# A two-layer hybrid decoder step: each attention product with V issued whole, sample by sample and group by group

## The chip, the core and the metric

The kernel runs on one core of a Trainium2 chip. Its metric is the device time of one execution in microseconds (us), here the median of three runs. The profile is that of one execution, as the hardware profiler recorded it; "PE" is TensorE's matmul side and "PEld" its weight loads, DVE is VectorE, ACT ScalarE, POOL GpSimd.

## What is computed

One inference step of two layers: layer 0 has indexed sparse attention, layer 1 a causal pooling mixer, each followed by a squared-ReLU MLP. There are 1024 new prompt positions and 8 sample sequences of 4 new tokens with 512 cached positions each. The change touches the attention of layer 0, for the prompt and for the samples. Shortened to that:

```python
def dsa_block(qb, qib, wib, posb, keys, vals, kidx, k_sel):
    ...
    _, idx = lax.top_k(score, k_sel)                 # the indexer picks 256 positions (129 for samples)
    ...
    s = jnp.einsum('nqgrd,nqkgd->nqgrk', q, k_g) * (HEAD_DIM ** -0.5)
    s = jnp.where(valid, s, -jnp.inf)
    p = jax.nn.softmax(s, axis=-1)
    o = jnp.einsum('nqgrk,nqkgd->nqgrd', p, v_g)     # the product with V
```

There are 8 query heads of 128 columns and 2 key/value heads, so 4 query heads (a group) share one. The kernel does not gather: it masks the positions that were not picked with a large negative number.

## The kernel before

All is float32 (the large projections in three float32r products). The program is a row of blocks; every engine has its own instruction stream in each, written out by hand, with counting semaphores between them. No scheduler moves anything: each engine does its work in the order in which the loops write it. Between two blocks all engines meet.

**The sample attention** (its last part is the block from L1642). Probabilities of four samples at a time (G = 0 and 1) lie in `ssm`. The steps n = 0 to 7 of PE's loop end with `turn_probs(g)` at n = 4, 5 (five transposes, which ScalarE copies to `pts`), `pv(0)` at n = 6 and `pv(1)` at n = 7, and behind the loop `turn_results(0)` and `turn_results(1)`. `pv(G)` multiplies, for the four samples j of the group, the probabilities (32 columns: 8 heads x 4 tokens) with the four cached pages of V and with the four new rows `vn`. The result of sample j goes to the partitions 32j to 32j+31 of bank G. The page n is the outer loop, the sample j the inner one. ScalarE then copies the bank to `srows`, PE transposes it, and VectorE makes 8 copies per group into `qt`, the last work of the block.

**The prompt attention** (the block of L1785 and on). The 8 tiles t of 128 queries have 8 heads h each: 64 steps, n = 8t + h. For each of them:

- PE: `qk(n)`, 128 queries against 128(t+1) keys, into one of two pairs of PSUM banks. It waits until VectorE has done with step n-2.
- VectorE: adds the mask and takes the maximum (L1908), scales it (L1911), and takes the reciprocal of the sum for the step before (L1882). Between the steps of tiles 2 to 6 it also does one of seven pieces of the mask of tile t+1 (L1616 to L1632); the piece of the fifth head is a scan.
- ScalarE: exp with its sum (L1864) for step n, and then the copies (L1855) of the transposed probabilities of step n-3, in this order.
- POOL: multiplies the probabilities with the reciprocal (L1875).
- PE: `turn(n)`, t+1 transposes of the probabilities, `AHEAD` = 3 steps later. They fill the banks 6 and 7 in turn, four transposes a bank; a bank is filled again once ScalarE has copied it.
- PE: `pv(m, part)`: for group m (m = 2t + g, the heads 4m to 4m+3) t+1 matmuls of 128x512 over the positions. They are cut into four parts, one behind the turn of each of the steps 4m+7 to 4m+10 (`PV_AFTER` = 7). VectorE copies the result to `qt` (L1887) behind its step 4m+11.

PE's loop is this:

```python
for n in range(N + PV_AFTER):
    if n < N:
        qk(n)
    if 0 <= n - AHEAD < N:
        turn(n - AHEAD)
    if n >= PV_AFTER:
        pv(*divmod(n - PV_AFTER, GROUP))
```

Of the kernel before, what the change touches and what calls it, by code (L numbers as in the profile page):

```python
# [16 lines left out]
NB = 8  # L17
DT = 4
PAST = 512
PAGE = 128  # L20
PAGES = PAST // PAGE
HEADS = 8
HD = 128
KV = 2
GROUP = HEADS // KV
# [4 lines left out]
QW, KW, IW = HEADS * HD, KV * HD, IH * ID  # L30
# [33 lines left out]
AHEAD = 3  # L64
# [79 lines left out]
def hybrid_step(nc, x_prompt, x_sample, cache_k, cache_v, cache_kidx, state_pool, page_table, c_prompt, c_sample,  # L144
# [3 lines left out]
    with ctx:  # L148
# [140 lines left out]
        vpg = [vpg8[:, b] for b in range(NB)]  # L289
# [4 lines left out]
        vn = put("vn", [DT, NB, KW])  # L294
        mks = put("mks", [P, 2, SL])
        pts = put("pts", [P, 2, PAGES + 1, P])
# [10 lines left out]
        def bank(i):  # L307
            return pair[i // 2][:, i % 2, :]
# [51 lines left out]
        vpg_in = [sem(f"vpg_in{i}") for i in range(NB)]  # L360
# [5 lines left out]
        spt_t, spt_done, spv_done = sem("spt_t"), sem("spt_done"), sem("spv_done")  # L366
# [4 lines left out]
        p_t, p_copied, pv_ready, pv_empty = sem("p_t"), sem("p_copied"), sem("pv_ready"), sem("pv_empty")  # L371
# [1270 lines left out]
        with nc.Block() as block:  # L1642
# [5 lines left out]
            @block.tensor  # L1648
            def _(pe):
                def turn(n):  # L1650
                    pe.wait_ge(mod_row, m0 + n + 1)
                    mod_turns(pe, bank(6 + n % 2)[:, 256:512], mrow1[:, n % 2, :])

                def step(n):
                    weights = mod1_landed(pe, M_PROJ + M_INDEX + M_SELECT + n)
                    if n >= 2:
                        pe.wait_ge(mod_done, m0 + n - 1)
                    mod_product(pe, bank(6 + n % 2), weights)
                    if n >= 1:
                        turn(n - 1)  # L1660

                def mask(g):

                    if g == 0:
                        pe.wait_ge(smask_done, 1)
                    else:
                        pe.wait_ge(mk_done, 1)
                    rb = cst[0:NS, C_RB + P * g:C_RB + P * (g + 1)]
                    pe.matmul(pair[0][:, 0, :], rb, scs[:, 0:PAST], start=True, stop=True)
                    pe.matmul(pair[0][:, 1, 0:DT], rb, scs[:, PAST:SL], start=True, stop=True).then_inc(mk_mm, 1)  # L1670

                def turn_probs(g):

                    pe.wait_ge(sp_done, g + 1)
                    for n in range(PAGES):
                        pe.transpose(bank(2 + 2 * g)[:, n * P:(n + 1) * P], ssm[:, g, n * P:(n + 1) * P], ident)
                    pe.transpose(bank(3 + 2 * g)[0:DT, 0:P], ssm[:, g, PAST:SL], ident).then_inc(spt_t, 1)

                def pv(G):

                    if G == 0:
                        pe.wait_ge(mk_done, 2)
                        pe.wait_ge(vn_in, 16)
                    for j in range(4):
                        pe.wait_ge(vpg_in[4 * G + j], 16 * PAGES)
                    pe.wait_ge(spt_done, 2 * G + 2)
                    for n in range(PAGES):
                        for j in range(4):
                            r = slice(32 * j, 32 * j + 32)
                            pe.matmul(bank(G)[r, 0:KW], pts[:, G, n, r], vpg[4 * G + j][:, n, :], start=(n == 0),  # L1690
                                      stop=False)
                    for j in range(4):
                        r = slice(32 * j, 32 * j + 32)
                        pe.matmul(bank(G)[r, 0:KW], pts[0:DT, G, PAGES, r], vn[:, 4 * G + j, :], start=False,
                                  stop=True).then_inc(spv_done, 1)

                def turn_results(G):
                    pe.wait_ge(srows_done, G + 1)
                    pe.wait_ge(mod_done, m0 + M_REST)
                    for g in range(KV):  # L1700
                        ins = pe.transpose(bank(6 + G)[:, g * P:(g + 1) * P], srows[:, G, g * P:(g + 1) * P], ident)
                    ins.then_inc(sres_t, 1)

                for n in range(6 + 2):
                    if n < M_REST:
                        step(n)
                    elif n == M_REST:
                        turn(n - 1)
                    if n in (1, 2):
                        mask(n - 1)  # L1710
                    if n in (4, 5):
                        turn_probs(n - 4)
                    if n >= 6:
                        pv(n - 6)
                for G in range(2):
                    turn_results(G)

            @block.scalar
            def _(act):
# [65 lines left out]

        qk_list = [(t, h) for t in range(TILES) for h in range(HEADS)]
        turn_list = [(t, h, a) for t, h in qk_list for a in range((t + 4) // 4)]
        PV_AFTER = AHEAD + GROUP
        with nc.Block() as block:
            @block.sync  # L1790
            def _(sp):
# [4 lines left out]
            def turns_of(n):  # L1796
                return [(m, a) for m, (t, h, a) in enumerate(turn_list) if (t, h) == qk_list[n]]

            @block.tensor
            def _(pe):  # L1800
# [19 lines left out]
                                               ss[:, n % SR, j * P:(j + 1) * P], ident)  # L1820
                        ins.then_inc(p_t, 1)

                def pv(m, part):

                    t, g = divmod(m, KV)
                    if part == 0:
                        pe.wait_ge(p_copied, turns_of(GROUP * m + GROUP - 1)[-1][0] + 1)
                        if m >= 2:
                            pe.wait_ge(pv_empty, m - 1)
                    for j in range(part * (t + 1) // GROUP, (part + 1) * (t + 1) // GROUP):  # L1830
                        ins = pe.matmul(bank(m % 2), vr[:, j, g * P:(g + 1) * P], pt[m % 2][:, j, :], start=(j == 0),
                                        stop=(j == t))
                    if part == GROUP - 1:
                        ins.then_inc(pv_ready, 1)

                N = len(qk_list)
                for n in range(N + PV_AFTER):
                    if n < N:
                        qk(n)
                    if 0 <= n - AHEAD < N:  # L1840
                        turn(n - AHEAD)
                    if n >= PV_AFTER:
                        pv(*divmod(n - PV_AFTER, GROUP))

            @block.scalar
            def _(act):
# [32 lines left out]
            def _(dve):  # L1879
# [1 line left out]
                    dve.wait_ge(exp_done, n + 1)  # L1881
                    dve.reciprocal(small[:, 12 + n % SR:13 + n % SR], small[:, 8 + n % SR:9 + n % SR]).then_inc(rec_done, 1)  # L1882

                def take_pv(m):
                    t, g = divmod(m, KV)
                    dve.wait_ge(pv_ready, m + 1)
                    dve.tensor_copy(qt[:, GROUP * g:GROUP * (g + 1), t * P:(t + 1) * P],  # L1887
                                    bank(m % 2).rearrange("p (r c) -> p r c", r=GROUP)).then_inc(pv_empty, 1)
# [2 lines left out]
                chain(dve, dve.memset(causal[:, 0:P], 0.0), "v", vchain)  # L1891
                chain(dve, dve.tensor_copy(causal[:, P:2 * P], cst[:, C_CM:C_CM + P]), "v", vchain)
                N = len(qk_list)
                for n in range(N + PV_AFTER + 1):
                    if n < N:
                        t, h = qk_list[n]
                        L = P * (t + 1)
# [14 lines left out]
                                          ALU.mult).then_inc(neg_done, 1)  # L1912
                    if 1 <= n <= N:
                        recip(n - 1)
                    if n >= PV_AFTER + GROUP and (n - PV_AFTER) % GROUP == 0:
                        take_pv((n - PV_AFTER) // GROUP - 1)

# [597 lines left out]
```

## Times and profile before

| | |
|---|---|
| median of 3 runs | 2383.11 us (2382.59 to 2388.89) |
| the profiled execution's own time | 2383.11 us |
| its span, first to last instruction | 2381.4 us |
| mean granted TensorE clock | 0.972 |
| PE busy | 2237.2 us (94%) in 13854 instructions |
| VectorE busy | 1011.1 us (42%) |
| ScalarE busy | 777.1 us (33%) |
| GpSimd busy | 633.9 us (27%) |

The span is the time from the first to the last instruction of the program; the run's own time has 1.7 us more around it. Busy shares are averages over stages with different limits, so what one stage is worth is read from its own stretch of the trace. The granted clock is TensorE's: 1.00 is 2.4 GHz and 0.50 is 1.2 GHz. A float32 matmul stands in the records as two passes, each with its own weight load. Passes are pipelined, so the times of two of them may overlap although they go through the array one behind the other.

### The profile page before, as it was taken

How to read it: one execution, taken by the hardware profiler on the slowest of the kernel's cores; microseconds unless marked ns; L12 is line 12 of the kernel's file. 1: busy time of each engine (PE TensorE's matmuls, PEld its weight loads, DVE VectorE, ACT ScalarE, POOL GpSimd, SP SyncE). 2: the span in 40 equal slices, each digit the busy share in tenths (PEclk: the TensorE clock that was granted, in tenths of full speed). 3: DMA queues.
4: the chain of work that ended last, by engine and by line, in shares of the span. 5: the costliest groups of instructions: out<-in, count | busy, mean ns of one | idle time of the engine just before them, and what ended most of it. 6: DMA issues, size and time to landing. Idle time of an engine off the chain costs nothing. (4 is left out here: it accounts for less than half of the span.)

```text
span 2381.4 us, 37312 instructions
## 1 busy us (share of the span) xinstructions
PE 2237.2 (94%) x13854; PEld 2058.8 (86%) x13854; DVE 1011.1 (42%) x2500; ACT 777.1 (33%) x1410; POOL 633.9 (27%) x387
## 2 busy tenths in 40 slices
PE   5998899589989999999999999889999999999997
PEld 4885488345578999999999999878999999999996
DVE  2425788776435433233233233456332332332335
ACT  4204577655534312212212212444112122122123
POOL 4110111257736222222222222441222222222223
PEclk8998999789999999999999999999999999999999
DMA  8454464400033111111111112101111111111111
GB/s 307 133 169 139 143 212 145 141 19 1 1 126 88 45 54 45 44 44 45 52 44 44 44 45 73 35 13 35 52 45 44 44 49 48 44 44 44 49 39 73
DMA packets 208671, 170.31 MB, mean 72 GB/s; under 512 B 14478, under 2 KB 202110, under 8 KB 208566
## 3 DMA queue, kind: packets, MB, share of 16 engines
q1 hardware_dynamic: 201917, 154.64, 20.9%
q10 hardware_dynamic: 4160, 8.65, 1.0%
q0 software_dynamic: 2496, 5.77, 0.9%
q8 instruction: 56, 0.92, 0.2%
q14 instruction: 42, 0.34, 0.0%
HBM read 155.85 MB, written 11.64 MB: 70 GB/s over the span
## 5 line engine op out<-in xcount | busy, mean ns | idle before, releaser
L523 PE MATMUL pair<-hhi,whi 128*128 128x352 f32 x2184 | 717.1, 328 | 33.3 <-DVE hlo L724 8.8
L524 PE MATMUL pair<-hlo,whi 128*128 128x352 f32 x2184 | 705.6, 323 | 0.0
L525 PE MATMUL pair<-hhi,wlo 128*128 128x352 f32 x2184 | 705.4, 323 | 0.0
L2137 POOL TENSOR_TENSOR wlo<-wraw,whi 128x1024 fp32r<-128x1024 f32 x127 | 304.6, 2399 | 1145.9 <-ACT whi L2087 1144.7
L523 PE MATMUL pair<-hidh,whi 128*128 128x352 f32 x1536 | 495.9, 323 | 0.0
L524 PE MATMUL pair<-hidl,whi 128*128 128x352 f32 x1536 | 493.1, 321 | 0.0
L525 PE MATMUL pair<-hidh,wlo 128*128 128x352 f32 x1536 | 492.6, 321 | 0.0
L535 DVE SCALAR_TENSOR_TENSOR x<-pair,mod,x 128x352 f32<-128x352 f32 (+1 forms) x432 | 247.3, 572 | 515.5 <-PE pair L525 514.5
L523 PEld LDWEIGHTS pair<-hhi,whi 128*128 128x128 f32 x2184 | 413.1, 189 | 44.4 <-issue 24.1
L524 PEld LDWEIGHTS pair<-hlo,whi 128*128 128x128 f32 x2184 | 414.1, 190 | 0.4
L525 PEld LDWEIGHTS pair<-hhi,wlo 128*128 128x128 f32 x2184 | 412.6, 189 | 0.5
L2087 ACT ACTIVATE whi<-wraw 128x1024 fp32r<-128x1024 f32 x126 | 132.6, 1053 | 609.6 <-PE pair L525 609.6
L2189 DVE TENSOR_TENSOR squ<-relu 128x352 f32<-128x352 f32 x192 | 101.5, 529 | 496.7 <-ACT relu L2095 496.6
L524 PEld LDWEIGHTS pair<-hidl,whi 128*128 128x128 f32 x1536 | 288.9, 188 | 0.0
L523 PEld LDWEIGHTS pair<-hidh,whi 128*128 128x128 f32 x1536 | 288.7, 188 | 0.0
L525 PEld LDWEIGHTS pair<-hidh,wlo 128*128 128x128 f32 x1536 | 288.1, 188 | 0.0
L2095 ACT ACTIVATE relu<-pair 128x352 f32<-128x352 f32 x192 | 89.0, 464 | 472.0 <-PE pair L525 472.0
L493 POOL TENSOR_TENSOR wlo<-wraw,whi 128x1024 fp32r<-128x1024 f32 x36 | 88.9, 2472 | 280.6 <-ACT whi L489 280.6
L1875 POOL TENSOR_SCALAR ss<-ss,small 128x128 f32<-128x128 f32 (+7 forms) x64 | 118.4, 1853 | 82.3 <-DVE small L1882 81.8
L2193 DVE TENSOR_TENSOR hidl<-squ,hidh 128x352 fp32r<-128x352 f32 x192 | 100.8, 525 | 21.1 <-DVE squ L2189 1.9
L2097 ACT ACTIVATE hidh<-relu 128x352 fp32r<-128x352 f32 x192 | 95.8, 499 | 6.1
L1451 ACT ACTIVATE junk_a<-score,cand 128x1024 f32<-128x1024 f32 (+2 forms) x93 | 83.9, 902 | 42.5 <-DVE cand L1532 30.7
(276 smaller groups left out, 1968.6 us busy)
## 6 DMA issues: line engine op xcount, KB each, us to landing
wraw<-in_w_up_dram SPq DMA_DIRECT2D x64, 512.0 KB, 3.9
wraw<-in_w_down_dram SPq DMA_DIRECT2D x64, 512.0 KB, 3.4
mraw_i<-in_w_mod_dram SPq DMA_DIRECT2D x20, 1024.0 KB, 7.1
mraw_q<-in_w_mod_dram SPq DMA_DIRECT2D x12, 1024.0 KB, 5.1
mraw<-in_w_mod_dram SPq DMA_DIRECT2D x8, 1024.0 KB, 9.1
wraw<-in_dsa_w_in_dram SPq DMA_DIRECT2D x16, 512.0 KB, 6.0
mraw_w<-in_w_mod_dram SPq DMA_DIRECT2D x8, 1024.0 KB, 5.2
wraw<-in_dsa_w_o_dram SPq DMA_DIRECT2D x16, 512.0 KB, 4.0
```

Source lines behind the costliest of these rows:

```text
L493: pool.tensor_tensor(wlo[:, slot, :], wraw[:, slot, :], whi[:, slot, :], ALU.subtract).then_inc(lo_ready, 1)
L523: pe.matmul(out, a, hi[:, kr, r], start=(n == 0), stop=False)
L524: pe.matmul(out, a, lo[:, kr, r], start=False, stop=False)
L525: last = pe.matmul(out, b, hi[:, kr, r], start=False, stop=(n == len(ks) - 1))
L535: ins = dve.scalar_tensor_tensor(out=xs, in0=ps[:, 0:n], scalar=mod[:, layer, gate + d, 0:1], in1=xs, op0=ALU.mult, op1=ALU.add)
L1875: pool.tensor_scalar(ss[:, n % SR, 0:L], ss[:, n % SR, 0:L], small[:, 12 + n % SR:13 + n % SR], None, ALU.mult).then_inc(prob_done, 1)
L2087: act.activation(whi[:, slot(k), :], wraw[:, slot(k), :], ACT.Copy).then_inc(hi_ready, 1)
L2095: act.activation(relu[:, p % 3, :], up_bank(f, c, first)[:, 0:CW], ACT.Relu).then_inc(up_empty, 1)
L2097: act.activation(hidh[:, f, c * CW:(c + 1) * CW], relu[:, p % 3, :], ACT.Square).then_inc(square_done, 1)
L2137: pool.tensor_tensor(wlo[:, slot(k), :], wraw[:, slot(k), :], whi[:, slot(k), :], ALU.subtract).then_inc(lo_ready, 1)
L2189: dve.tensor_tensor(squ[:, p % 3, :], relu[:, p % 3, :], relu[:, p % 3, :], ALU.mult).then_inc(hid_square, 1)
L2193: dve.tensor_tensor(hidl[:, f, c * CW:(c + 1) * CW], squ[:, p % 3, :], hidh[:, f, c * CW:(c + 1) * CW], ALU.subtract).then_inc(hid_ready, 1)
```

## The change

In the sample attention `pv` now takes one sample b = 4G + j at a time: its four pages and its new rows stand in a row on one strip of 32 partitions, and then comes the next sample. It waits for the pages of its own sample alone. PE's loop has eight such steps, and `turn_results(0)` stands behind `pv(5)`.

In the prompt attention `pv` is no longer cut: the t+1 matmuls of group m stand together behind the turn of step 4m+7, where the first part stood. VectorE's copy of the result comes behind its step 4m+9 instead of 4m+11. The order of the other instructions on every engine is as before.

```diff
-                def pv(G):
-
-                    if G == 0:
+                def pv(b):
+                    G, j = divmod(b, 4)
+                    if b == 0:
                         pe.wait_ge(mk_done, 2)
                         pe.wait_ge(vn_in, 16)
-                    for j in range(4):
-                        pe.wait_ge(vpg_in[4 * G + j], 16 * PAGES)
+                    pe.wait_ge(vpg_in[b], 16 * PAGES)
                     pe.wait_ge(spt_done, 2 * G + 2)
+
+                    r = slice(32 * j, 32 * j + 32)
                     for n in range(PAGES):
-                        for j in range(4):
-                            r = slice(32 * j, 32 * j + 32)
-                            pe.matmul(bank(G)[r, 0:KW], pts[:, G, n, r], vpg[4 * G + j][:, n, :], start=(n == 0),
-                                      stop=False)
-                    for j in range(4):
-                        r = slice(32 * j, 32 * j + 32)
-                        pe.matmul(bank(G)[r, 0:KW], pts[0:DT, G, PAGES, r], vn[:, 4 * G + j, :], start=False,
-                                  stop=True).then_inc(spv_done, 1)
+                        pe.matmul(bank(G)[r, 0:KW], pts[:, G, n, r], vpg[b][:, n, :], start=(n == 0), stop=False)
+                    pe.matmul(bank(G)[r, 0:KW], pts[0:DT, G, PAGES, r], vn[:, b, :], start=False,
+                              stop=True).then_inc(spv_done, 1)
...
-                for n in range(6 + 2):
+                for n in range(6 + NB):
...
-                    if n >= 6:
+                    if 6 <= n < 6 + NB:
                         pv(n - 6)
-                for G in range(2):
-                    turn_results(G)
+                    if n == 6 + 5:
+                        turn_results(0)
+                turn_results(1)
...
-                def pv(m, part):
-
-                    t, g = divmod(m, KV)
-                    if part == 0:
-                        pe.wait_ge(p_copied, turns_of(GROUP * m + GROUP - 1)[-1][0] + 1)
-                        if m >= 2:
-                            pe.wait_ge(pv_empty, m - 1)
-                    for j in range(part * (t + 1) // GROUP, (part + 1) * (t + 1) // GROUP):
+                def pv(n):
+                    t, h = qk_list[n]
+                    g = h // GROUP
+                    m = 2 * t + g
+                    pe.wait_ge(p_copied, turns_of(n)[-1][0] + 1)
+                    if m >= 2:
+                        pe.wait_ge(pv_empty, m - 1)
+                    for j in range(t + 1):
                         ins = pe.matmul(bank(m % 2), vr[:, j, g * P:(g + 1) * P], pt[m % 2][:, j, :], start=(j == 0),
                                         stop=(j == t))
-                    if part == GROUP - 1:
-                        ins.then_inc(pv_ready, 1)
+                    ins.then_inc(pv_ready, 1)
 
                 N = len(qk_list)
-                for n in range(N + PV_AFTER):
+                for n in range(N + AHEAD + 1):
                     if n < N:
                         qk(n)
                     if 0 <= n - AHEAD < N:
                         turn(n - AHEAD)
-                    if n >= PV_AFTER:
-                        pv(*divmod(n - PV_AFTER, GROUP))
+                    if n > AHEAD and (n - AHEAD) % GROUP == 0:
+                        pv(n - AHEAD - 1)
...
-                    if n >= PV_AFTER + GROUP and (n - PV_AFTER) % GROUP == 0:
-                        take_pv((n - PV_AFTER) // GROUP - 1)
+                    if n >= AHEAD + 3 and (n - AHEAD - 2) % GROUP == 0:
+                        take_pv(n - AHEAD - 3)
```

Two places show what moved on PE. The first is the end of the sample attention. `vpg` are the pages of V, `vn` the new rows, `pts` the transposed probabilities; L1701, in the changed kernel L1697, are the transposes of the results.

```order
-L1690 MATMUL pair<-vpg_140,pts 32x256 x16
-L1694 MATMUL pair<-vn,pts 32x256 x4
-L1690 MATMUL pair<-vpg_140,pts 32x256 x16
-L1694 MATMUL pair<-vn,pts 32x256 x4
-L1701 MATMUL pair<-cst,srows 128x128 x4
+L1689 MATMUL pair<-vpg_140,pts 32x256 x4
+L1690 MATMUL pair<-vn,pts 32x256
+L1689 MATMUL pair<-vpg_140,pts 32x256 x4
+L1690 MATMUL pair<-vn,pts 32x256
```

The sixteen matmuls of four samples on pages, which went round the four strips, have become four for one sample and then its new rows; this pair of rows stands there eight times, with two transposes behind the sixth and two behind the eighth.

The second place is PE in tile t = 4 of the prompt attention (queries against 640 keys). L1808 is QK, L1819 the turn, L1831 the product with V. Before:

```order
L1831 MATMUL pair<-pt_149,vr 128x512
L1808 MATMUL pair<-kt,qt 128x512
L1808 MATMUL pair<-kt,qt 128x128
L1819 MATMUL pair<-cst,ss 128x128 x5
L1831 MATMUL pair<-pt_149,vr 128x512
L1808 MATMUL pair<-kt,qt 128x512
L1808 MATMUL pair<-kt,qt 128x128
L1819 MATMUL pair<-cst,ss 128x128 x5
L1831 MATMUL pair<-pt_149,vr 128x512
```

In the changed kernel, where the lines are L1804, L1815 and L1827:

```order
L1827 MATMUL pair<-pt_149,vr 128x512 x4
L1804 MATMUL pair<-kt,qt 128x512
L1804 MATMUL pair<-kt,qt 128x128
L1815 MATMUL pair<-cst,ss 128x128 x5
L1804 MATMUL pair<-kt,qt 128x512
L1804 MATMUL pair<-kt,qt 128x128
L1815 MATMUL pair<-cst,ss 128x128 x5
L1804 MATMUL pair<-kt,qt 128x512
L1804 MATMUL pair<-kt,qt 128x128
L1815 MATMUL pair<-cst,ss 128x128 x5
```

Before, one or two matmuls with V stand between every turn and the next QK. Now all of a group stand in one place, and three steps have none.

## Rows read from the trace of the kernel before

**Rows 1.** Busy time in two stretches of the prompt attention; columns in the header.
```profile
core 0: us, PE busy (x) PEld busy (x) DVE busy (x) ACT busy (x) POOL busy (x), PEclk, DMA share, GB/s
540.00:560.00 20.00, 18.62 (x79) 10.98 (x78) 14.29 (x39) 11.72 (x29) 15.71 (x8) 1.00 0.00 0
625.00:650.00 25.00, 24.23 (x97) 13.41 (x96) 9.95 (x27) 13.61 (x25) 17.17 (x8) 1.00 0.00 1
```

**Rows 2.** Timeline, end of the sample attention: start us, us, engine, line, what, count.
```profile
484.02 2.60 PE L1690 MATMUL pair<-vpg,pts 128*32 128x256 f32 x32
...
486.55 0.63 PE L1694 MATMUL pair<-vn,pts 4*32 4x256 f32 x8
...
487.12 1.94 PE L1690 MATMUL pair<-vpg,pts 128*32 128x256 f32 x32
...
489.55 0.44 PE L1701 MATMUL pair<-cst,srows 128*128 128x128 f32 x2
...
490.09 1.39 DVE L1782 COPY qt<-pair 128x16 f32<-128x16 f32 x16 [3.30 <-PE pair L1701]
...
490.20 0.44 PE L1701 MATMUL pair<-cst,srows 128*128 128x128 f32 x2 [0.21 <-ACT srows L1731]
```

**Rows 3.** Timeline of the keys' product of the samples, one strip a time.
```profile
428.80 2.88 PE L1420 MATMUL pair<-kts,qps 128*32 128x512 f32 x4
...
446.67 1.90 PE L1420 MATMUL pair<-kts,qps 128*32 128x512 f32 x4
...
447.13 0.11 PEld L1420 LDWEIGHTS pair<-kts,qps 128*32 128x32 f32 x1 [0.32 <-issue]
```

**Rows 4.** Timeline, the last products with V of the prompt.
```profile
654.96 8.75 PE L1831 MATMUL pair<-pt,vr 128*128 128x512 f32 x20
```

**Rows 5.** Timeline in tile t = 4 of the prompt attention.
```profile
549.45 0.82 DVE L1908 CUSTOM_DVE_ANT_0 ss<-pair,score 128x640 f32<-128x640 f32 x1
...
552.05 0.74 PE L1819 MATMUL pair<-cst,ss 128*128 128x128 f32 x5 [0.94 <-ACT pt L1855]
...
554.57 0.71 PE L1819 MATMUL pair<-cst,ss 128*128 128x128 f32 x5
...
555.11 1.02 PE L1831 MATMUL pair<-pt,vr 128*128 128x512 f32 x2
...
555.97 1.24 PE L1808 MATMUL pair<-kt,qt 128*128 128x512 f32 x4
...
557.35 0.82 DVE L1908 CUSTOM_DVE_ANT_0 ss<-pair,score 128x640 f32<-128x640 f32 x1 [0.94 <-DVE score L1632]
```

**Rows 6.** Timeline, VectorE's first L1908 of the tiles t = 4, 5, 6, 7.
```profile
538.61 0.82 DVE L1908 CUSTOM_DVE_ANT_0 ss<-pair,score 128x640 f32<-128x640 f32 x1 [0.73 <-PE pair L1808]
...
560.39 0.96 DVE L1908 CUSTOM_DVE_ANT_0 ss<-pair,score 128x768 f32<-128x768 f32 x1 [1.36 <-PE pair L1808]
...
586.59 1.09 DVE L1908 CUSTOM_DVE_ANT_0 ss<-pair,score 128x896 f32<-128x896 f32 x1 [1.11 <-PE pair L1808]
...
616.41 1.22 DVE L1908 CUSTOM_DVE_ANT_0 ss<-pair,score 128x1024 f32<-128x1024 f32 x1 [1.30 <-PE pair L1808]
```

**Rows 7.** Timeline in tile t = 6.
```profile
602.64 1.09 DVE L1908 CUSTOM_DVE_ANT_0 ss<-pair,score 128x896 f32<-128x896 f32 x1
...
605.72 0.95 PE L1819 MATMUL pair<-cst,ss 128*128 128x128 f32 x7 [0.46 <-ACT pt L1855]
...
606.51 1.02 PE L1831 MATMUL pair<-pt,vr 128*128 128x512 f32 x2
...
607.37 1.67 PE L1808 MATMUL pair<-kt,qt 128*128 128x512 f32 x4
...
609.17 1.09 DVE L1908 CUSTOM_DVE_ANT_0 ss<-pair,score 128x896 f32<-128x896 f32 x1 [1.29 <-PE pair L1808]
```

**Rows 8.** Busy time and granted clock (PEclk) in stretches of the sample attention; columns as above.
```profile
427.40:430.80 3.40, 3.40 (x10) 1.61 (x10) 2.08 (x8) 2.38 (x7) 1.63 (x3) 0.50 0.72 212
430.80:464.90 34.10, 21.02 (x110) 9.93 (x108) 29.61 (x101) 26.65 (x57) 10.38 (x19) 1.00 0.53 155
464.90:485.40 20.50, 13.76 (x74) 8.29 (x78) 13.95 (x39) 4.39 (x9) 0.00 (x0) 0.50 0.01 2
```

More of the change, by code:

```diff
@@ L1787, in hybrid_step @@
         turn_list = [(t, h, a) for t, h in qk_list for a in range((t + 4) // 4)]
-        PV_AFTER = AHEAD + GROUP
         with nc.Block() as block:
@@ L1882, in recip, with take_pv @@
                     dve.reciprocal(small[:, 12 + n % SR:13 + n % SR], small[:, 8 + n % SR:9 + n % SR]).then_inc(rec_done, 1)
-                def take_pv(m):
-                    t, g = divmod(m, KV)
+                def take_pv(n):
+                    t, h = qk_list[n]
+                    g = h // GROUP
+                    m = 2 * t + g
                     dve.wait_ge(pv_ready, m + 1)
@@ L1893, in _ @@
                 N = len(qk_list)
-                for n in range(N + PV_AFTER + 1):
+                for n in range(N + AHEAD + 3):
                     if n < N:
```

## The prediction, made before the changed kernel ran

> **What bounds the kernel now.** I read the times and the page first: the profiled execution spans 2381.4 us and is the run of 2383.11 us, which is also the median, so 1.7 us lie around the span and a change in the span can be put straight on the median. The chain of waits that ended last names only the final normalisation and says nothing of this place, so I went to the two stretches that the change touches: the sample attention near 484 to 492 us, and the prompt attention from 492 to 664 us.
>
> In the second, PE is busy 24.2 of 25 us late, and 18.6 of 20 us in the middle [rows 1]: PE is the bound, with short waits in between. In the first, PE is the only engine at work: VectorE waits 3.30 us for the last transposes and then copies for 1.39 us [rows 2], and the block ends. What PE gains or loses there goes to the end of the kernel in full.
>
> **Change 1, the sample product with V (pages).** Each of the 20 matmuls of a group G is two passes in the records (32 and 8 of them for 16 and 4 matmuls [rows 2]). Today j is the inner loop, so four passes in a row write four different 32-partition strips of the bank. The records show that these four run together: 32 passes of about 0.38 us each fit in 1.94 us, and from the first pass of the second group (487.12) to the transposes behind it (489.55) are 2.43 us for ten rounds of four, the two changes of shape between 128-row and 4-row passes included [rows 2]. Serial, 32 passes at a round each could not fit.
>
> After the change n is the inner loop: five matmuls, ten passes, all on one strip, and then the next strip. Passes on one strip follow each other and do not overlap: the keys' product L1420 has that form today, four passes of 512 columns in 1.90 us, a weight load of 0.11 us behind 0.32 us without one, so one each 0.43 us [rows 3], and 256 columns at half of that are the 0.216 us of a round here (1.94 less 0.38, over seven, is 0.22). So a batch costs ten rounds alone, 2.43 us, and eight batches 19.4 us in place of 2 x 2.43 = 4.9: **+14.6 us**. The results of G = 0 are now turned between batches 5 and 6: two transposes, 0.44 us [rows 2], on PE's path: +0.4. At the tail nothing comes back: the 16 copies today end at 491.48, the last transposes about 490.6 and half the copies 0.7 later, 491.3 at best, so at most 0.15. What waits on the semaphores (probabilities, pages of V) had landed for both groups (the DMA share from 464.9 to 485.4 us is 0.01 [rows 8]), so the waits moved into each batch hold nothing; no DMA and no semaphore count moves. I take +15.0, with 14 as the lower end (if the changes of shape cost nothing more with one strip).
>
> The Trainium skill ("TensorEngine Tiling (Array Packing)", Tiling Modes, Key Properties) says that a change of tiling mode drains TensorE; here there are 16 such changes in place of 4. The trace agrees mildly: the distance from the 128-row passes to the 4-row ones is already inside the 2.43 us. By a full drain of the 0.38 us of one pass it would be under 1 us more.
>
> **Change 2, the prompt product with V.** The matmuls are the same (t+1 per group of four heads, m = 0 to 15), two passes of 0.43 us each: 20 passes take 8.75 us at the end [rows 4]. Today they are cut in four parts, at steps 4m+7 to 4m+10; afterwards all stand at step 4m+7 (a burst), and VectorE's copy out comes at step 4m+9 instead of 4m+11. PE's work is unchanged. What changes is the cover: in today's steps each part lies between a turn and the next QK, and gives the other engines time. Afterwards three steps have only QK and turn, and are shorter than the chain beside them.
>
> That chain is: turn(n-3) needs its PSUM bank, which ScalarE empties for head n-4, queued behind exp(n-1), which needs the masked maximum (L1908) of n-1, which needs QK(n-1). It is in today's trace: L1908 starts at 549.45 and takes 0.82, and the turn starts at 552.05, ended by ScalarE's pt, so from L1908's end to the turn E = 1.78 us [rows 5]. With names for t = 4 from the same rows: R = 0.82 (L1908), turn 0.54 (554.57 to 555.11), QK to its L1908 1.38 (555.97 to 557.35).
>
> Start the count at L1908 of the first head after a burst. Turn two steps on waits until R + E = 2.60; then turn 0.54 and QK 1.38, and L1908 of the third head starts at 4.52. The turn just before the next burst waits for that head: 4.52 + 2.60 = 7.12. Then turn 0.54, the burst, QK 1.38 to the next first L1908. So half a tile costs 2 x (R + E + turn + QK) + burst = 9.04 + burst. The bursts inside t = 4 are four and five matmuls (8 and 10 passes, 3.44 and 4.30): 12.48 + 13.34, and 0.2 as the last QK is a t = 5 one: 26.0 us. Today the tile takes 560.39 - 538.61 = 21.8 [rows 6]: **+4.3**. VectorE's mask steps and the L1887 copy, which now falls between the second and third L1908, take nearly as long as PE's path there, so I count them as covered; if they are not, some 0.1 to 0.3 a half more.
>
> For t = 6: R 1.09, E = 605.72 - 603.73 = 1.99, turn 0.79, QK 1.80 [rows 7]: 11.34 + 5.16 and 11.34 + 6.02, and 0.2: 34.1 against 616.41 - 586.59 = 29.8 [rows 6]: +4.3. For t = 5, between them, 4. For t = 2 and 3 a head has one bank, so the turn has more room, but the burst itself waits for the copies of head n-4, behind exp(n-1): three L1908 in a row and one E, which I estimate at the same 4 each, half of it at t = 1, and 0.5 at t = 0. At t = 7 the two chains come again (about +3.5), but the parts of m = 12 that today are left when it begins (three of four, 5.25 matmuls, 4.5 us) are already done: -1. Sum 0.5 + 2 + 4 + 4 + 4.3 + 4 + 4.3 - 1 = **+22 us**. Bounds: below 0, or a few us of gain, if the two QK banks and four score buffers cover everything; above 28, if each of the 12 waits between t = 1 and t = 6 also takes the second bank's copy, 0.5 us.
>
> **Sum.** 2383.1 + 15.0 + 22 = **2420 us**, 1.5% slower. A measurement of this kernel can tell about 0.3%, 7 us, from no change.
>
> **Rivals.**
> *The bursts are absorbed.* PE is the bound, its work is the same, and the burst also hides VectorE's long scan at the fifth head of each tile. Against it: the turn that waits today with parts in between [rows 5]. Change 2 then costs 0 and the time is 2383 + 15 = 2398. Chance 0.17, with small costs up to 8 us in it.
> *The slow clock holds through change 1.* From 464.9 to 485.4 us PE has 0.5 of its clock (1.2 GHz) [rows 8]; it rises within the first group. If narrow passes one at a time do not bring it up, a round is 0.43 us, a batch 4.3, eight of them 34.6 in place of 5.5: +29, total 2434. Against it: from 427.4 to 430.8 PE was busy throughout, more than half of it with the narrow serial L1420, and at 430.8 the clock went to 1.00 and stayed while such passes went on [rows 8]. The Trainium skill ("TensorE: Matmul & The Clock Gate", Part 1) says that it is PE's busy-ness that releases the throttle, and by that rule the trace agrees. Chance 0.12.
> *Weight loads come out from behind the passes.* With successive passes on one strip, 80 loads of 0.11 us [rows 3] would add 8.8: 2429. The Trainium skill (the same page, Part 3, What overlaps and what doesn't) says that a load overlaps running matmuls only where its row group differs, and speaks for this. The rows speak against it: L1420's passes keep their 0.43 us with a load for each. Chance 0.03.
> *Not slower at all.* The waits of the prompt attention vanish: At t = 4 the eight QKs take 8 x 1.07 = 8.6 us (2.5 passes of 0.43 each), the turns 4.0, the eight matmuls of the parts 6.9, together 19.5 of the tile's 21.8 us [rows 5, 6]. These 2.3 us of waits, seven times at most 16, are what the bursts could give back if they let the other engines run far enough ahead to feed the three short steps. To come within 0.3% of today change 2 has to give back 8 us, and for 2383 all 15. The scan is the one thing I see released, and the two QK banks let VectorE run only two heads ahead. Chance 0.03.
>
> **How the numbers follow.** The forecast has 0.58, with its own range 2411 to 2428. With absorbed bursts 0.17, slow clock 0.12, exposed loads 0.03, not slower 0.03, and 0.07 for longer chains than the sum, beyond 2428. A range of 2400 to 2434 leaves out most of the first rival's 2398 and the ends: about 2 in 10. Faster by over 0.3% 0.01, within it 0.02, slower 0.97.
>
> **What would show it.** Change 1: the narrow L1689 passes 0.216 us apart, not in fours, about 2.4 us a batch; the sample product from 484 to 504 us; the first L1804 near 507. Change 2: eight to sixteen L1827 passes in a row once in four heads; behind them, turns (L1815) that wait for ScalarE's pt two and four steps on; from the first L1908 of a tile to that of the next 26 us at t = 4 and 34 at t = 6. It is wrong if t = 4 to 6 keep 22, 26 and 30 us (absorbed), or if the batches take over 4 us (clock), or 3.3 (loads).

## The result, and the profile after

The changed kernel takes 2426.49 us (median of 4 runs, 2425.33 to 2427.43), the kernel before beside it on the same chip 2386.0 us (4 runs, 2382.59 to 2393.71). The ratio is 1.017, with a 95% interval of 1.0154 to 1.0185: 40.5 us slower. The prediction was 2420 us, with a range of 2400 to 2434.

The profiled execution spans 2425.0 us against 2381.4. I cut both at the same marks: the first pass of the samples' product with V, the first QK of the prompt, and the last pass of the prompt's product with V.

| stretch | before | after | difference |
|---|---|---|---|
| up to the samples' product with V | 484.0 | 486.0 | +2.0 |
| from it to the first QK of the prompt | 7.8 | 22.5 | +14.8 |
| from there to the last pass with V | 171.3 | 195.4 | +24.0 |
| the rest | 1718.3 | 1721.1 | +2.8 |

The first and last rows hold no changed instruction. Over the 14 profiled kernels of this study, which alter neither, the first mark lies anywhere between 481.4 and 487.2 us and the rest between 1718.2 and 1725.3, so I count these 4.8 us as scatter. The second row lies between 7.8 and 8.8 us in the six profiles that leave the samples alone (mean 8.5), and between 22.2 and 22.5 in the three with this change (mean 22.4). The kernel before shows the lowest of its six values, so its +14.8 holds up to 0.8 us of scatter; the means differ by 13.9.

The samples' product of the changed kernel, in the timeline (start us, us, engine, line, what, count):

```profile
486.04 2.90 PE L1689 MATMUL pair<-vpg,pts 128*32 128x256 f32 x8
488.87 0.61 PE L1690 MATMUL pair<-vn,pts 4*32 4x256 f32 x2
489.42 1.91 PE L1689 MATMUL pair<-vpg,pts 128*32 128x256 f32 x8
491.26 0.61 PE L1690 MATMUL pair<-vn,pts 4*32 4x256 f32 x2
491.81 1.92 PE L1689 MATMUL pair<-vpg,pts 128*32 128x256 f32 x8
...
501.36 0.44 PE L1697 MATMUL pair<-cst,srows 128*128 128x128 f32 x2
...
507.05 0.44 PE L1697 MATMUL pair<-cst,srows 128*128 128x128 f32 x2 [0.47 <-ACT srows L1728]
508.57 1.19 PE L1804 MATMUL pair<-kt,qt 128*128 128x128 f32 x4 [1.08 <-PEq L1642]
```

Against [rows 2]: a group of x32 in 1.94 us has become four groups of x8 in 1.91 us each. The eight passes of one sample take as long as the 32 of four samples did. From one batch to the next there are 2.39 us (489.42 to 491.81).

Busy time of the same stretch, of the start of the prompt attention, and of tile t = 4 (columns: stretch, its length, each engine's busy time and count, then the granted clock, the DMA share and GB/s):

```profile
488.00:508.50 20.50, 19.02 (x80) 7.29 (x78) 2.22 (x19) 0.77 (x2) 0.00 (x0) 1.00 0.00 0
508.57:518.80 10.23, 9.64 (x29) 6.64 (x30) 5.15 (x37) 4.79 (x22) 4.25 (x8) 0.50 0.37 105
568.21:593.57 25.36, 21.86 (x89) 12.54 (x88) 15.48 (x43) 12.06 (x29) 17.93 (x8) 1.00 0.00 0
```

Tile t = 4 before:

```profile
538.61:560.39 21.78, 20.40 (x87) 12.10 (x86) 15.65 (x43) 12.06 (x29) 16.64 (x9) 1.00 0.00 0
```

From 488.0 on TensorE's granted clock is 1.00, its full level (2.4 GHz), through the serial passes. In tile 4 PE is idle for 3.5 us where it was idle for 1.4, and it has one matmul with V more to do: a burst of four and one of five, where the parts were eight. That matmul (two passes, 0.86 us) comes earlier and is missing in tile 7. By the cut in `pv(m, part)` the same holds in tiles 0, 1, 2, 5 and 6, and tile 7 has six fewer. One half of tile t = 4 shows the holes:

```profile
575.00 0.33 PE L1815 MATMUL pair<-cst,ss 128*128 128x128 f32 x1 [1.13 <-ACT pt L1850]
...
575.17 3.61 PE L1827 MATMUL pair<-pt,vr 128*128 128x512 f32 x8
...
578.61 1.24 PE L1804 MATMUL pair<-kt,qt 128*128 128x512 f32 x4
...
579.99 0.82 DVE L1905 CUSTOM_DVE_ANT_0 ss<-pair,score 128x640 f32<-128x640 f32 x1 [3.11 <-PE pair L1804]
...
582.59 0.74 PE L1815 MATMUL pair<-cst,ss 128*128 128x128 f32 x5 [1.11 <-ACT pt L1850]
...
584.61 0.82 DVE L1905 CUSTOM_DVE_ANT_0 ss<-pair,score 128x640 f32<-128x640 f32 x1
...
587.21 0.74 PE L1815 MATMUL pair<-cst,ss 128*128 128x128 f32 x5 [0.76 <-ACT pt L1850]
587.64 0.83 ACT L1859 ACTIVATE ss<-ss,small 128x640 f32<-128x640 f32 x1 [0.40 <-DVE small L1908]
...
587.79 4.46 PE L1827 MATMUL pair<-pt,vr 128*128 128x512 f32 x10
...
592.08 1.45 PE L1804 MATMUL pair<-kt,qt 128*128 128x512 f32 x4
...
593.57 0.96 DVE L1905 CUSTOM_DVE_ANT_0 ss<-pair,score 128x768 f32<-128x768 f32 x1 [5.90 <-PE pair L1804]
```

The bursts are the two L1827 rows. After the first of them VectorE has waited 3.11 us for a QK; PE then waits 1.11 and 0.76 us for ScalarE's pt, two and four steps on. The turn waits as in [rows 5], but no part of a product now stands in the steps between to use the time.

The list of waits over the prompt attention says it for all tiles (engine, line, what it waited for: us in total, times, longest). After:

```profile
DVE ss L1905 <- PE pair L1804: 65.5, 24, 8.2
...
PE pair L1815 <- ACT pt L1850: 14.7, 19, 1.1
...
PE pair L1827 <- ACT pt L1850: 6.5, 7, 1.4
...
PE pair L1815 <- POOL ss L1870: 3.7, 9, 0.8
```

Before, where L1908, L1808 and L1819 are the same steps:

```profile
DVE ss L1908 <- PE pair L1808: 31.1, 20, 2.9
...
PE pair L1819 <- ACT pt L1855: 4.5, 10, 1.1
```

PE waits 21.2 us for ScalarE's pt where it waited 4.5, which names 16.7 of the 24.0 us. VectorE's waits for QK have doubled: 57 of the 65.5 us stand at the first maximum behind a burst, as the 3.11 and 5.90 us above.

From a tile's first masked maximum to that of the next (the last column: from t = 7's to the first pass of the last group's product), in us:

| tile | 0 | 1 | 2 | 3 | 4 | 5 | 6 | 7 |
|---|---|---|---|---|---|---|---|---|
| before | 6.8 | 9.1 | 13.0 | 17.2 | 21.8 | 26.2 | 29.8 | 40.3 |
| after | 8.5 | 11.5 | 17.3 | 21.4 | 25.4 | 29.9 | 33.9 | 40.0 |
| difference | +1.7 | +2.4 | +4.3 | +4.2 | +3.6 | +3.7 | +4.1 | -0.3 |
| predicted | +0.5 | +2 | +4 | +4 | +4.3 | +4 | +4.3 | -1 |

### The profile page after: what moved, and what is told of

The parts are those of the page before. It is cut to its first block and busy times, and to the rows that moved or that the text cites. A ratio compares the mean times of both kernels' runs of the same rounds, so it can differ in the third digit from the quotient of the medians.

```text
span 2425.0 us, 37314 instructions
## 1 busy us (share of the span) xinstructions
PE 2261.8 (93%) x13854; PEld 2067.1 (85%) x13854; DVE 1014.5 (42%) x2500; ACT 777.4 (32%) x1410; POOL 640.0 (26%) x387
## 3 DMA queue, kind: packets, MB, share of 16 engines
q1 hardware_dynamic: 201917, 154.64, 20.5%
## 5 line engine op out<-in xcount | busy, mean ns | idle before, releaser
L523 PEld LDWEIGHTS pair<-hhi,whi 128*128 128x128 f32 x2184 | 413.8, 189 | 43.9 <-issue 22.1
L1870 POOL TENSOR_SCALAR ss<-ss,small 128x128 f32<-128x128 f32 (+7 forms) x64 | 124.3, 1952 | 112.6 <-DVE small L1877 112.2
```

Of the source, the lines that this page charges most:

```text
L523: pe.matmul(out, a, hi[:, kr, r], start=(n == 0), stop=False)
L1870: pool.tensor_scalar(ss[:, n % SR, 0:L], ss[:, n % SR, 0:L], small[:, 12 + n % SR:13 + n % SR], None, ALU.mult).then_inc(prob_done, 1)
```

## The experiments

Ratios are to the kernel before, from runs on the same chip, with 95% intervals. "Samples" is the second row of the first table, "prompt" the third, both from the profiled execution. Where a kernel ran once, only these rows are read, not its whole time.

### The two changes apart

The first kernel has only the hunks on `pv(b)` and its loop, the second only those on the prompt's product with V and its copy.

```text
 samples alone: def pv(G) -> def pv(b), for n in range(6 + NB), turn_results(0) at n == 6 + 5
 prompt alone:  all t + 1 matmuls of a group at step 4m + 7, VectorE's copy at 4m + 9
```

> Only the sample product with V is changed (one strip at a time, results of G = 0 turned behind the sixth sample); the prompt product stays cut in four parts. Theory: passes on one strip do not overlap, 2.4 us a sample, so the first QK of the prompt comes about 14.8 us later against the start of the sample product, and the whole is 15 us (0.6%) slower than before. Rival (the cost is in the prompt and this part overlaps with something): under 5 us.

Measured: 2401.17 us (4 runs), ratio 1.0072 (1.0045 to 1.0098). Samples 22.40, prompt 172.13.

> Only the prompt product with V is changed (one burst a group); the samples stay as before. Theory: +22 to +24 us (0.9 to 1.0%), the tiles t = 2 to 6 each 3.5 to 4.3 us longer, the last tile unchanged. Rival (the burst is absorbed, and the difference comes from elsewhere, such as the clock behind the longer sample stage): +0 to 8 us.

Measured: 2411.18 us (4 runs), ratio 1.0111 (1.0094 to 1.0128). Samples 8.81, prompt 196.32. Tiles t = 3 to 7 agree with the changed kernel within 0.02 us. Tile 2 has 19.0 instead of 17.3. Its granted clock fell to 0.50 for 3.4 us with PE busy throughout; half of the 3.4 us is the difference:

```profile
516.00:519.40 3.40, 3.40 (x5) 1.35 (x5) 1.14 (x2) 1.01 (x3) 2.18 (x2) 0.50 0.01 2
```

The parts add up: 0.72% and 1.11% make 1.8%, against 1.7% for both. Neither hides the other.

### ScalarE's order, after and before

The theory says that a burst costs time because ScalarE's copy of head n-4, which frees the bank for turn(n-3), stands behind exp(n-1). The same edit in both kernels puts the copies first.

```diff
+                    if n >= AHEAD:
+                        copies(n - AHEAD)
                     ... exp of head n ...
-                    if n >= AHEAD:
-                        copies(n - AHEAD)
```

> The changed kernel, with one thing moved: ScalarE does the copies of the transposed probabilities of step n-3 ahead of exp(n) instead of behind it. Theory (the turn waits for a copy that queues behind exp(n-1)): the turn's wait for ScalarE's pt goes, and of the 24 us of the prompt part all but about 4 come back: some 2407 us, tiles t = 4 to 6 within 1 us of the kernel before. Rival A (VectorE, with its mask pieces and the copy of the result, is what the three short steps wait for): under 5 us come back. Rival B (GpSimd's chain takes over at once): about half comes back, 12 us.

Measured: 2404.0 us (4 runs), ratio 1.0077 (1.006 to 1.0094). Samples 22.18, prompt 175.66: 19.7 of the 24.0 us came back with the bursts in place. Its waits over the same part of the program:

```profile
ACT pt L1850 <- PE pair L1815: 59.5, 38, 6.5
...
PE pair L1815 <- POOL ss L1870: 8.9, 16, 1.1
...
PE pair L1827 <- ACT pt L1850: 0.7, 1, 0.7
PE pair L1815 <- ACT pt L1850: 0.7, 2, 0.3
```

The 21.2 us of PE waiting for ScalarE are 1.4 us; now ScalarE waits for PE (59.5 us). What comes up in their place is GpSimd's scaling of the scores (8.9 us, 3.7 before the edit). The waits for ScalarE are thus shown to come from the order of its queue. Tiles 4 to 6 did not come within 1 us of the kernel before, as expected: they took 23.6, 27.6 and 31.7 us, 1.4 to 1.9 more, and tile 7 took 36.0, 4.3 less.

> The kernel before with the same move on ScalarE: copies of step n-3 ahead of exp(n). Theory: its turns wait for ScalarE too, though less, some 2.3 us of waits a tile in all; a part of them goes: 3 to 10 us faster (0.1 to 0.4%). Rival (those waits are VectorE's scan and GpSimd): within 2 us of before. Other side: exp(n) now waits for the turn, and the maximum's chain grows: slower by up to 5 us.

Measured: 2378.92 us (10 runs), ratio 0.9976 (0.9965 to 0.9986). Prompt 164.06 in place of 171.34. So the order costs the kernel before 7.3 us of its prompt too. The four profiles give this for the prompt:

| | parts | bursts | difference |
|---|---|---|---|
| exp first | 171.3 | 195.4 | +24.0 |
| copies first | 164.1 | 175.7 | +11.6 |

With the copies first the bursts still cost 11.6 us. So of the 24.0, 12.4 need the order of ScalarE's queue, and 11.6 do not. Of the 11.6, PE's waits for GpSimd name 5.7: they are 8.9 us with bursts and 3.2 with the parts:

```profile
PE pair L1819 <- POOL ss L1875: 3.2, 7, 0.9
```

The rest of the 11.6 was not traced. A part of these differences is the clock: at the start of the prompt it was at half for 3.4 us in both kernels with the copies first, for 6.8 in the kernel before and for 10.2 in the changed one. Tiles 2 to 7 ran at full clock in all four, and there the bursts cost 19.6 us with exp first and 9.5 with the copies first.

### Half-sized bursts

```diff
+                    if part % 2:
+                        return
-                    for j in range(part * (t + 1) // GROUP, (part + 1) * (t + 1) // GROUP):
+                    for j in range(part * (t + 1) // GROUP, (part + 2) * (t + 1) // GROUP):
 ...
-                    if part == GROUP - 1:
+                    if part == GROUP - 2:
```

> The prompt product in two halves, at steps 4m+7 and 4m+9 (samples as before, ScalarE as before). Theory of the chain: at t = 4 to 6 the turns two and four steps behind a burst wait for ScalarE just as with one burst, since neither step before them has a part; so these tiles stay 3.5 to 4.3 us longer, though the burst is halved; tiles 2 and 3 lose most of their 4 us; in all +12 to +18 us against the kernel before. Rival (each burst costs what exceeds the buffers, so by its length): half of the 24 us or less in every tile, 1 to 2 us at t = 4 to 6, in all +6 to +10.

Measured: 2399.41 us (4 runs), ratio 1.0066 (1.0049 to 1.0083). Prompt 184.95: +13.6. The tiles t = 0 to 7 take 0, 1.0, 0.6, 0.9, 1.5, 3.7, 3.2 and 2.7 us more than before. PE in tile 5:

```profile
574.95 0.84 PE L1819 MATMUL pair<-cst,ss 128*128 128x128 f32 x6 [1.14 <-ACT pt L1857]
575.63 1.88 PE L1833 MATMUL pair<-pt,vr 128*128 128x512 f32 x4
577.35 1.45 PE L1808 MATMUL pair<-kt,qt 128*128 128x512 f32 x4
578.64 0.82 PE L1819 MATMUL pair<-cst,ss 128*128 128x128 f32 x6
579.30 1.46 PE L1808 MATMUL pair<-kt,qt 128*128 128x512 f32 x4
581.78 0.85 PE L1819 MATMUL pair<-cst,ss 128*128 128x128 f32 x6 [1.03 <-ACT pt L1857]
```

Every second turn waits 1.0 to 1.1 us; the two that wait have half a product behind them and none before them in the step. The chain therefore sets in with half bursts too, and the total is the theory's. For tiles 4 to 6 it had 3.5 to 4.3 us each; tile 5 took that, tile 6 a little less, and tile 4 with 1.5 fits the rival. Part of the gap is work: the full bursts bring one matmul more (0.86 us) into each of these tiles than the parts did, and the halves do so at t = 5 alone. The rest of it, that at the start of t = 4 the turns wait less, I put down to tile 3's heads, which fill one bank each; this was not tested.

### What makes the serial samples dear

The prediction takes one cause, that ten passes stand in a row on one strip. A change of shape between 128-row and 4-row passes comes with it, 16 times in place of 4. Five kernels part the two.

```text
 new rows last:   pages of sample b alone; at j == 3 a loop over the new rows of all four samples
 two strips:      only at odd j: for n in range(PAGES): for i in (j - 1, j): pages; then both new rows
 two pages:       for n0 in range(0, PAGES, 2): for j in range(4): for n in (n0, n0 + 1): pages
 waits first:     the waits of all four samples at j == 0, in "new rows last" and in "samples alone"
```

> Samples only, as in the first experiment, but the new rows of the four samples of a group stand together behind its pages, so that the shape of the passes changes 4 times and not 16. The page products stay one strip at a time. Theory (serial passes are the cost, a change of shape about 0.1 us beyond a pass): 12 of the 16 pairs' extra go and the new rows run four at a time again, a group takes 4 x 8 x 0.216 + 0.9 = 7.8 us in place of 9.6; from the start of the sample product to the first QK 22.4 - 3.6 = 19 us. Rival (the changes of shape are most of the cost): under 14 us.

Measured: one run of 2389.12 us, samples 14.50. The theory's 19 fell, and the rival's "under 14" was just missed.

```profile
483.28 5.43 PE L1689 MATMUL pair<-vpg,pts 128*32 128x256 f32 x32
488.64 0.63 PE L1693 MATMUL pair<-vn,pts 4*32 4x256 f32 x8
489.20 2.81 PE L1689 MATMUL pair<-vpg,pts 128*32 128x256 f32 x16
```

Sixteen passes on two strips take 2.81 us; one after the other at 0.216 us they would take 3.6 (15 x 0.216 and the last pass's 0.38). By their starts in the trace, the second strip's first pass begins with the first strip's fifth (490.098 and 490.092 us). So passes that are issued later, on another strip, do start beside earlier ones when no change of shape stands between. Half of the 4-row passes also end a sum and raise a semaphore, but that is not what holds the others: the first passes of the four raise nothing, and they still start 0.31 us behind the last 128-row pass (488.640 after 488.331), though three of their strips had long been free; and the four that raise one start within 20 ns, each on its own strip (488.880 to 488.900).

> Samples only, with two samples at a time (page outer, two strips inner). Theory: two passes run together, so four pairs take 2.4 us each, 4 x 2.4 in place of 8 x 2.4: from the start of the sample product to the first QK 22.4 - 9.6 = 12.8 us. Rival (only all four strips in turn run together, or the gain is from the order of the loads): 20 us or more.

Measured: one run of 2392.75 us, samples 12.47, as expected: 16 passes on two strips in turns take the same 1.92 us as eight on one.

```profile
484.62 1.92 PE L1692 MATMUL pair<-vpg,pts 128*32 128x256 f32 x16
486.47 0.62 PE L1696 MATMUL pair<-vn,pts 4*32 4x256 f32 x4
487.02 1.92 PE L1692 MATMUL pair<-vpg,pts 128*32 128x256 f32 x16
```

> Samples only: the kernel before, with two pages in a row on each strip before the next strip comes (runs of 4 passes a strip where before had 2 and the changed kernel 8); the new rows of a group stay together behind its pages, and both results are turned at the end as before. In the fifth experiment the first passes of the next strip ran beside the fifth and later ones of the strip before. Theory (a pass may start when it stands about four places behind one that runs, if its strip is free and no change of shape lies between): two strips run together all the time, 17 to 18 rounds a group in place of 8, from the start of the sample product to the first QK 7.8 + 2 x 9.5 x 0.216 = 12 us. Rival (the window reaches further, six places or more): three or four strips together, under 10 us. Rival (no overlap beyond neighbours' ends): over 15 us.

Measured: one run of 2386.37 us, samples 7.56. The theory's 12 fell, the rival was right.

```profile
488.06 1.97 PE L1691 MATMUL pair<-vpg,pts 128*32 128x256 f32 x32
489.96 0.63 PE L1695 MATMUL pair<-vn,pts 4*32 4x256 f32 x8
```

Four passes in a row on one strip cost nothing: the 32 passes take 1.97 us where in turns they took 1.94.

> The fifth experiment (samples one strip at a time, new rows of a group last) with the four samples' waits all ahead of the group's first sample, so that no wait stands between two samples. There each strip's first passes ran beside the fifth to eighth of the one before: 14.5 us from the start of the sample product to the first QK; with runs of four passes a strip and no wait between them all four ran together. Theory (the waits between samples hold the next strip's passes back): the four strips now run together, 8 to 10 us. Rival (the look-ahead is bounded, a run of eight passes is too long for it): 14 to 15 us as before.

Measured: one run of 2396.81 us, samples 15.35. The theory's 8 to 10 fell: the waits between samples are not what bounds the overlap. The 16 passes of two strips take the same 2.81 us, and the 0.85 more than in "new rows last" lie in the first group, where the clock was low for longer:

```profile
487.19 6.28 PE L1691 MATMUL pair<-vpg,pts 128*32 128x256 f32 x32
...
493.96 2.81 PE L1691 MATMUL pair<-vpg,pts 128*32 128x256 f32 x16
...
497.07 2.81 PE L1691 MATMUL pair<-vpg,pts 128*32 128x256 f32 x16
```

> The first experiment (samples one strip at a time, each with its new rows, 16 changes of shape) with the waits of a group ahead of its first sample. Theory (a change of shape is a barrier: passes of one shape do not start while those of the other run): 22 to 22.5 us from the start of the sample product to the first QK, unchanged. Rival (the waits between samples were the barrier): under 15 us.

Measured: one run of 2401.18 us, samples 22.13, as good as unchanged. With the waits out of the way in both kernels, only the place of the 4-row passes differs: 15.35 us with 4 changes between 128-row and 4-row passes, 22.13 with 16. The Trainium skill ("TensorEngine Tiling (Array Packing)", Tiling Modes, Key Properties) says that a change of mode drains the array, while tiles of one mode work on their own. The runs agree with both halves: behind 4-row passes nothing on another strip starts early, and without them it does.

So of the 14.8 us some 7 to 8 come with the new rows' place behind each sample (22.4 less 14.5, 22.1 less 15.4). They have two parts. In "new rows last" twenty pairs of page passes run side by side that ran one behind the other, twelve in the first group and eight in the second, which makes 20 x 0.216 = 4.3 us of overlap that the changes of shape forbid. The other 3.6 us stood in its expectation: the new rows run four at a time again, and twelve changes are gone. The remaining 7 of the 14.8 are mainly runs of eight passes on a strip, which let a neighbour overlap by half only. Why a neighbour may start at the fifth pass and not before is open; a count of places does not explain it, since in "two pages" passes twelve places behind the first still run beside it.

### A kernel that beats both

Once ScalarE's copies stand first, VectorE's reciprocal of the row sum, which GpSimd's scaling waits for, can go ahead of the next masked maximum.

```diff
+                                if 3 <= t <= 5:
+                                    recip(n - 1)
                                 ... masked maximum of head n ...
-                    if 1 <= n <= N:
+                    early = n < N and qk_list[n][1] > 0 and 3 <= qk_list[n][0] <= 5
+                    if 1 <= n <= N and not early:
                         recip(n - 1)
```

> The kernel before with ScalarE's copies first, and in tiles 2 to 6 VectorE's reciprocal of step n-1 ahead of the maximum of step n instead of behind it. Theory: with ScalarE out of the way the turn waits for GpSimd, which waits for this reciprocal; its chain gets shorter by one maximum (0.55 to 1.1 us), and another 2 to 6 us go: 2373 to 2377 against 2379 with the copies first alone. Rival (VectorE now waits for exp in its own stream): no gain, or slower than with the copies first alone by up to 4 us.

Measured (in tiles 2 to 6): 2377.43 us (9 runs), ratio 0.9967 (0.9957 to 0.9977), prompt 163.18. Against the copies first alone it gave 0.9 us of the prompt and not the 2 to 6 expected: t = 2 loses 1.4, t = 3 to 5 gain 0.8, 1.0 and 0.5.

> The kernel before with ScalarE's copies first, and VectorE's reciprocal early in tiles 3 to 5 alone, which each got 0.5 to 1.0 us shorter by it (tile 2 got 1.4 longer). Theory: the prompt stage is 162 us (171.3 before, 164.1 with the copies first alone), the whole 0.35 to 0.4% faster than before, 2376 to 2378. Rival (the tiles' gains are given back at their borders): the same as with the copies first alone, 164 us and 0.25%.

Measured (in tiles 3 to 5): 2375.51 us (5 runs), ratio 0.9956 (0.9942 to 0.9969), prompt 162.20 as expected. It is 0.44% faster than the kernel before.

## Why the prediction came out as it did

**The total.** 2420 stood against 2426.5, inside the range. Of the 6.5 us, 2.9 are the kernel before itself (2383.1 in the runs shown, 2386.0 beside the changed one). The two stages gave 38.8 where 37 was summed. The rest is scatter of parts that did not change.

**Change 1, +15.0 predicted, +14.8 measured (13.9 by the means).** The size was right: batches of 2.39 us for 2.43, and 22.5 us from the first pass to the first QK where 484 to 507 was foretold. The first batch took 3.4 us, since the low clock lasts until about 488. That one strip is done before the next one starts was right for this kernel, but by a cause that the prediction did not give, and so in part by luck. It put the serial order on the strip alone and priced the 16 changes of shape at under 1 us. With the new rows of a group behind all of its pages, the same serial page loops cost 14.5, not 22.4. The same error made two misses among the experiments, that of the new rows last and that of two pages a strip. The rows on which the step rested [rows 3] show only that passes on the *same* strip do not overlap.

**Change 2, +22 predicted, +24.0 measured.** The mechanism, a turn waiting for a copy behind exp(n-1), is shown as the wait that ends last: the order of ScalarE's loop alone gives back 19.7 us. It is not the whole price of the bursts, since with the copies first in both kernels they still cost 11.6 us. The prediction did not say what would be left without this wait. Its arithmetic can be checked on the rows of t = 4. From 579.99, R + E = 0.82 + 1.78 is 582.59, the turn's start to the hundredth; the third maximum starts at +4.62 where 4.52 was summed; the next turn, 584.61 + 2.60 = 587.21, exact again. This half tile took 13.58 us, and 13.34 with 0.2 had been summed. The other half (from 568.21, the tile's first maximum) took 11.78 where 12.48 was summed. Its last turn has only one transpose left when the wait ends (the x1 at 575.00), 0.17 us in place of 0.54, and starts at +6.79, not +7.12: the head before it is one of tile 3, with a single bank to empty, which the sum for t = 4 did not regard. That is the 0.7 by which t = 4 was oversized.

**The terms that missed.** Tile 0 was put at +0.5 and took +1.7. It now holds a whole matmul with V, where the first part of a single matmul was empty, and this falls into the stretch of half clock. In the kernel with the prompt's change alone, whose half clock lasts no longer than before (492.1 to 499.0, before 492.3 to 499.1), tile 0 takes 8.2 us, 1.45 more than before:

```profile
496.67 2.08 PE L1830 MATMUL pair<-pt,vr 128*128 128x512 f32 x2 [0.17 <-ACT pt L1853]
```

In the changed kernel the half clock lasts 10.2 us (508.6 to 518.8), to which I put down the other 0.26; this was not tested. Tile 7 was to give back 1 us and gave 0.3. The prediction took 5.25 matmuls as already done when it begins; by the code they are six (the seven of m = 12 are cut 1, 2, 2, 2), 5.2 us. So the new waits cost 4.9 us there and not 3.5. Tiles 2 and 3, an estimate by likeness, came within 0.3.

**The rivals.** *Absorbed bursts* fell: tiles 4 to 6 took 25.4, 29.9 and 33.9 us, not 22, 26 and 30. *The slow clock through change 1* fell: 1.00 from 488.0 to 508.5, at 19.0 of 20.5 us busy. *Exposed weight loads* fell. The line of the loads is

```profile
L1689 PEld LDWEIGHTS pair<-vpg,pts 128*32 128x32 f32 x58 | 5.8, 110 | 7.4 <-issue 2.8
```

A batch is ten passes 0.216 us apart, 2.16 us; with ten loads of 0.11 us added it would take 3.3, and it takes 2.39. So the loads lie under the passes. The Trainium skill ("TensorE: Matmul & The Clock Gate", Part 3, What overlaps and what doesn't) says that a load overlaps running matmuls only where its row group differs; here the row group and the strip are the same, and by that rule nothing would hide them. The measurement decides against it. *Not slower* fell with the first. *Longer chains than the sum* fell too, as the time stayed under 2428.

## What to carry to other kernels

Small pieces of the busiest engine's work can be the cover that lets the others catch up. Before they are gathered, follow the chain that each step in between must wait for, with its durations from the trace; here that gave each tile within 0.7 us from t = 2 on. Then ask what holds the steps once that chain is gone: here the bursts still cost 11.6 us. When such a chain runs through a queue, see whether the item that frees a buffer can go ahead of the item that is waited for anyway: two lines in ScalarE's loop were worth 7 us before the change and 20 after it. Where narrow products run on strips of the array, keep all passes of one shape together, and turn to the other shape once for all strips.

## What the runs showed of the hardware

- A change between 128-row and 4-row passes keeps passes on free strips from starting: 22.1 us with 16 changes, 15.4 with 4, the passes being the same. By itself it costs about 0.1 us: 0.31 us lie between the last 128-row pass's start and the first 4-row one's where two like passes are 0.216 apart.
- Passes on other strips overlap also when they are not issued in turns: runs of four passes a strip overlap fully (1.97 us for 32), runs of eight by half (2.81 us for 16).
- The granted clock fell to 0.50 at the start of the prompt attention in both kernels, for about 7 us before and 10.2 after; in the kernel with the prompt's change alone it fell once more in tile 2, for 3.4 us. PE was busy for 2.2 of the 4 us before that fall and for all of the 3.4 us behind it. What sets this was not tried.
